# A fused decoder step on eight cores: squares of the MLP activations on ScalarE and VectorE, every MLP weight subtraction on VectorE

**Profiler page.** One profiled execution on the slowest core, in us unless ns is written; L12 is line 12 of the kernel. 1 busy time (PEld: TensorE's weight loads), 2 busy tenths in 40 slices (PEclk: granted clock), 3 DMA queues, 4 the chain that ended last, 5 costly groups with the idle time before them and its releaser, 6 DMA issues.

```text
span 290.9 us, 4009 instructions; the slowest of 8 cores (284.7 to 290.9 us)
## 1 busy us (share of the span) xinstructions
PE 256.8 (88%) x1532; PEld 197.9 (68%) x1532; DVE 205.9 (71%) x291; ACT 161.1 (55%) x238; POOL 128.0 (44%) x96
## 2 busy tenths in 40 slices
PE   7499997999599999998979998589679939999991
PEld 2499997899499988877958654355346526666660
DVE  0657829999987766637978668938936963887934
ACT  2594194832444138744816849447527726777713
POOL 3046332613310513306750324797765794346440
PEclk9789999999989999758999999979959968999999
DMA  5998974704000499920114739958957975999601
GB/s 121 290 327 246 301 292 151 251 0 158 0 0 2 150 279 310 344 117 0 39 35 144 224 130 341 326 217 311 296 159 261 323 241 164 341 315 314 238 0 41
DMA packets 10533, 56.74 MB, mean 195 GB/s; under 512 B 2122, under 2 KB 2122, under 8 KB 5074
## 3 DMA queue, kind: packets, MB, share of 16 engines
q1 hardware_dynamic: 9142, 52.72, 54.9%
q0 software_dynamic: 224, 2.36, 2.5%
q10 hardware_dynamic: 1148, 1.41, 1.7%
HBM read 55.55 MB, written 0.93 MB: 194 GB/s over the span
## 4 chain that ended last, share of the span: by engine, by line
PE 61%; DVE 14%; POOL 8%; DMA 7%; issue 5%; ACT 4%; SPq 1%; DVEq 0%; ACTq 0%
PE pair L1299 10%; PE pair L1301 9%; PE pair L1300 9%; PE pair L1231 8%; POOL us L484 8%; DMA wraw<-in_win 4%; DMA xw<-in_x 3%; PE pair L1287 2%; DVE cacc L874 2%; PE pair L1320 1%; PE pair L1503 1%; PE pair L1642 1%; PE pair L1443 1%; DVE low L1063 1%; DVE rk L911 1%
## 5 line engine op out<-in xcount | busy, mean ns | idle before, releaser
L1063 DVE TENSOR_TENSOR low<-slot,uhi 128x1024 fp32r<-128x1024 f32 x54 | 80.7, 1518 | 21.4 <-ACT uhi L518 21.2
L518 ACT ACTIVATE uhi<-slot 128x1024 fp32r<-128x1024 f32 x72 | 75.3, 1057 | 26.8 <-PE pair L1301 25.8
L476 POOL TENSOR_TENSOR low<-slot,uhi 128x1024 fp32r<-128x1024 f32 x18 | 47.3, 2626 | 49.1 <-ACT uhi L518 49.1
L1231 PE MATMUL pair<-xh,whi 128*128 128x260 f32 x128 | 37.6, 294 | 0.0
L1231 PE MATMUL pair<-xl,whi 128*128 128x260 f32 x128 | 36.8, 287 | 0.0
L1231 PE MATMUL pair<-xh,wlo 128*128 128x260 f32 x128 | 36.7, 287 | 0.0
L484 POOL TENSOR_TENSOR us<-ru 72x512 f32<-72x512 f32 x8 | 29.8, 3720 | 9.1 <-DVE ru L1193 9.1
L1299 PE MATMUL pair<-uhi,xg2H 128*72 128x512 f32 x64 | 27.2, 426 | 1.2 <-DVE xg2L L1168 1.1
L1301 PE MATMUL pair<-uhi,xg2L 128*72 128x512 f32 x64 | 26.9, 420 | 0.0
L1300 PE MATMUL pair<-low,xg2H 128*72 128x512 f32 x64 | 26.8, 418 | 0.0
L1299 PE MATMUL pair<-uhi,hidH 128*72 128x512 f32 x64 | 26.0, 406 | 0.0
(11 more groups left out here) (317 smaller groups left out, 514.5 us busy)
## 6 DMA issues: line engine op xcount, KB each, us to landing
slot<-in_str SPq DMA_DIRECT2D x40, 1024.0 KB, 7.7
wraw<-in_win SPq DMA_DIRECT2D x8, 512.0 KB, 7.6
xw<-in_x SPq DMA_DIRECT2D x4, 520.0 KB, 10.7
wuq<-in_wuq SPq DMA_DIRECT2D x1, 1152.0 KB, 14.2
con<-in_con SPq DMA_DIRECT2D x1, 524.0 KB
wuk<-in_wuk SPq DMA_DIRECT2D x1, 512.0 KB, 9.4
wuv<-in_wuv SPq DMA_DIRECT2D x1, 512.0 KB, 4.3
slot<-in_str SPq DMA_DIRECT2D x1, 512.0 KB, 8.1
```

What stands on the lines that cost most here:

```text
L476: pool.tensor_tensor(lows[s][:, b, :], slots[s][:, b, :, :].rearrange("p k n -> p (k n)"), uhi[j % N_HIGH][:].bitcast(f32), ALU.subtract). ...
L518: act.activation(uhi[j % N_HIGH][:], slots[s][:, b, :, :].rearrange("p k n -> p (k n)"), ACT.Copy).then_inc(sem("hi_ready"), 1)
L1063: dve.tensor_tensor(lows[s][:, b, :], slots[s][:, b, :, :].rearrange("p k n -> p (k n)"), uhi[j % N_HIGH][:].bitcast(f32), ALU.subtract).t ...
L1231: m = pe.matmul(pair[u][:, h, 0:HALF], a[g % 3][:, k, :], b[:, k, h * HALF:(h + 1) * HALF], start=k == 0 and q == 0, stop=k == KT - 1 and ...
```

**Starting point.**

- time, median of 3 runs (lowest, highest): 295.06 us (294.61, 295.73)
- span of the profiled execution, its slowest core (core 0): 290.9 us (the page gives no other time of this execution)
- spans of the eight cores: 284.7 to 290.9 us
- PE, PE weight load busy: 256.8, 197.9 us
- DVE, ACT, POOL busy: 205.9, 161.1, 128.0 us
- mean granted TensorE clock, cores 0 to 7: 0.927 to 0.951
- read from HBM by core 0: 55.55 MB

**Task.**

```
x = x + mixer_block(x)                      # attention heads and SSM heads, one output projection
h = rmsnorm(x, norm_mlp)                    # x / sqrt(mean(x*x) + 1e-6) * norm_mlp
u = relu(h @ w_up)                          # w_up 1024 x 4096
x = x + (u * u) @ w_down                    # w_down 4096 x 1024
y = rmsnorm(x, norm_final)
```

**Modification.**

1. `on_pool(j)` is true only for j < 8. GpSimd keeps the subtractions of units 3 and 7; the 16 of the MLP's units go to VectorE, in the units' order. `lows_of_dve(j)` gives TensorE the count to wait for.
2. ScalarE computes `ru = relu(up)` (`rectified`, line 750 of the changed kernel), behind the conversion of unit 16 + 4m. It waits for `blocks_done` of the group and, from m = 2, for the product that last read the buffer.
3. VectorE computes `us = max(up, 0) * ru` from PSUM and SBUF in one scalar_tensor_tensor (line 1184), in the place of the old rectification, and signals `up_squared`. TensorE's bank wait in `hidden_turned`'s loop is for `up_squared`.
4. The factor is no longer applied to the hidden values. Since relu(a f) squared is f squared times relu(a) squared for f > 0, the last residual becomes `x + f*f*down`, a scalar_tensor_tensor (line 1144). f*f = 1 / (mean + eps) is made on VectorE by three small chained operations (lines 1150 to 1152); the first root on ScalarE goes.
5. On VectorE `low(11)` stands between `low(10)` and `gained(1)`.

```diff
 def on_pool(j):
-    return j % 4 == 3
+    return j % 4 == 3 and j < J_UP
+
+def lows_of_dve(j):
+    return j + 1 - min(j + 1, J_UP) // 4
...
-            for j in range(3, N_UNIT, 4):
+            for j in range(3, J_UP, 4):
...
-                m = (j - J_UP - 7) // 4
-                if 0 <= m < 8:
-                    pool.wait_ge(sem("up_relu"), m + 1)
-                    if m >= 2:
-                        pool.wait_ge(sem("hid_tr"), m - 1)
-                    pool.tensor_tensor(us[m % 2][:], ru[m % 2][:], ru[m % 2][:], ALU.mult).then_inc(sem("up_squared"), 1)
...
+            def rectified(m):
+                act.wait_ge(sem("blocks_done"), S_UP + 4 * m + 4)
+                if m >= 2:
+                    act.wait_ge(sem("up_squared"), m - 1)
+                act.activation(ru[m % 2][:], bank(UP_BANK[m % 4])[0:NO, :], ACT.Relu).then_inc(sem("up_relu"), 1)
...
-            root(0)
             for j in range(J_UP + 6, N_UNIT):
                 unit_high(j)
+                m = (j - J_UP - 8) // 4
+                if (j - J_UP) % 4 == 0 and 0 <= m < 8:
+                    rectified(m)
...
+            def scaled_residual(h):
+                dve.scalar_tensor_tensor(half(xt, h), bank(2 + h)[0:NO, :], small[0:NO, 24:25], half(xt, h), ALU.mult, ALU.add
+                                         ).then_inc(sem("res_ready"), 1)
+
+            def inverse_mean_square():
+                dve.wait_ge(sem("res_squared"), 2)
+                link(dve.tensor_tensor(small[0:NO, 23:24], small[0:NO, 20:21], small[0:NO, 21:22], ALU.add))
+                link(dve.tensor_scalar(small[0:NO, 23:24], small[0:NO, 23:24], 1.0 / D, EPS, ALU.mult, ALU.add))
+                dve.reciprocal(small[0:NO, 24:25], small[0:NO, 23:24]).then_inc(sem("scale_ready"), 1)
...
             low(10)
+            low(11)
             gained(1)
             low(12)
-            summed(0)
+            inverse_mean_square()
             low(13)
-            inverse_root(0)
...
-                    dve.wait_ge(sem("blocks_done"), S_UP + 4 * m + 4)
-                    if m == 0:
-                        dve.wait_ge(sem("scale_ready"), 1)
+                    dve.wait_ge(sem("up_relu"), m + 1)
                     if m >= 2:
-                        dve.wait_ge(sem("up_squared"), m - 1)
-                    dve.tensor_scalar(ru[m % 2][:], bank(UP_BANK[m % 4])[0:NO, :], 0.0, small[0:NO, 24:25], ALU.max, ALU.mult
-                                      ).then_inc(sem("up_relu"), 1)
+                        dve.wait_ge(sem("hid_tr"), m - 1)
+                    dve.scalar_tensor_tensor(us[m % 2][:], bank(UP_BANK[m % 4])[0:NO, :], 0.0, ru[m % 2][:],
+                                             ALU.max, ALU.mult).then_inc(sem("up_squared"), 1)
...
-                residual(2 + h)
+                if h == 0:
+                    dve.wait_ge(sem("scale_ready"), 1)
+                scaled_residual(h)
...
-                        pe.wait_ge(sem("lo_dve"), j - j // 4 + 1)
+                        pe.wait_ge(sem("lo_dve"), lows_of_dve(j))
...
-                    pe.wait_ge(sem("up_relu"), m_ - 3)
+                    pe.wait_ge(sem("up_squared"), m_ - 3)
```

More of the change, by code:

```diff
@@ L782, in _ @@
             squared(3)
-            root(1)
+            act.wait_ge(sem("res_summed"), 1)
+            act.activation(small[0:NO, 22:23], small[0:NO, 22:23], ACT.Sqrt, bias=eps[0:NO], scale=1.0 / D
+                           ).then_inc(sem("res_root"), 1)
             act.wait_ge(sem("scale_ready"), 2)
@@ L1145, in residual @@
             def residual(h):
[L1147 to L1159, removed]
+                dve.tensor_tensor(half(xt, h), half(xt, h), bank(2 + h)[0:NO, :], ALU.add).then_inc(sem("res_ready"), 1)
+            def scaled_residual(h):
[6 more added lines that the diff above has]
+                dve.reciprocal(small[0:NO, 24:25], small[0:NO, 23:24]).then_inc(sem("scale_ready"), 1)
             def gained(h):
@@ L1206, in _ @@
                     dve.wait_ge(sem("blocks_done"), N_STREAM)
-                residual(2 + h)
+                if h == 0:
+                    dve.wait_ge(sem("scale_ready"), 1)
+                scaled_residual(h)
                 dve.wait_ge(sem("res_ready"), h + 3)
                 dve.tensor_tensor(half(yt, h), half(xt, h), half(gf, h), ALU.mult).then_inc(sem("y_gained"), 1)
-            summed(1)
-            inverse_root(1)
+            dve.wait_ge(sem("res_squared"), 4)
+            dve.tensor_tensor(small[0:NO, 22:23], small[0:NO, 20:21], small[0:NO, 21:22], ALU.add
+                              ).then_inc(sem("res_summed"), 1)
+            dve.wait_ge(sem("res_root"), 1)
+            dve.reciprocal(small[0:NO, 25:26], small[0:NO, 22:23]).then_inc(sem("scale_ready"), 1)
             dve.wait_ge(sem("y_gained"), 1)
```

**Effect.** Change in run time: -7.0%.

| | before | changed |
|---|---|---|
| time, all runs of this comparison | 294.66 us (median of 5, 293.89 to 295.73) | 272.28 and 274.68 us |
| span of the profiled execution, slowest core | 290.9 us (core 0) | 272.4 us (core 4) |
| spans of the eight cores | 284.7 to 290.9 us | 264.5 to 272.4 us |

The ratio of the times is **0.9301, with a 95% interval of 0.9207 to 0.9394**: 20.6 us off 294.66, or 274.1 us. Three more runs of the changed kernel (286.16 to 288.74 us) were disturbed, with cores 6 and 7 at a mean granted clock of 0.86 to 0.87 where the others had 0.94 to 0.98, and are left out.

What follows compares the result with a forecast made beforehand. TensorE was taken to be held up by late GpSimd squares and the slow matmuls after them: -20.7 us, +1.4 for the stream, +0.8 for the slowest core, -18.5 in sum; 276.6, forecast as 276.5 us, range 273.5 to 281.5.

Steps and rivals of the forecast that it cites:

- the rival to which I gave 0.25: MLP stage: the weight stream never limits TensorE, so the full 20.7 us are gained, 274.4 us; chance 0.25.
- the case of 0.57: MLP stage: the weight stream becomes the limit and takes back part of TensorE's gain; own range 274.5 to 281; chance 0.57.
- TensorE's gain: MLP stage: waits for GpSimd's square and slow matmuls behind them vanish; 108.4 us become 87.7, a gain of 20.7 us.
- The two blocking each other: GpSimd's square takes 6.38 us instead of 1.03 beside VectorE's work; VectorE's subtractions average 1514 ns instead of 1.21 us.
- The rival in which the 1514 ns stay: VectorE becomes the bound as its subtractions stay slow: only -9.7 us, 285.4; 0.13 together with stray misses.
- VectorE full but not the bound: Up projection: with 16 more subtractions VectorE needs 5.7 us a group against TensorE's 5.8; cost 0.
- ScalarE, head and tail: ScalarE's added relu costs 0; unit 11's earlier subtraction 0.2 at most, below nothing 0.2; last residuals +0.1 at most.
- The stream gives back 1.4 us: After 172 us, 28.8 MB of weights at 325 GB/s take 88.6 us, ending at 265.6 against TensorE's 264.2.
- 0.8 for the slowest core: Added 0.8 us to core 0's stream estimate, since the slowest of eight cores counts.
- The signs that I named for a stream at its limit: DMA share near 1.0 from 172 to about 260, ScalarE waiting several us for chunks, landing time over 10 us.
- The clock: Whole stage: granted clock 1.0 forecast; rival has stream pauses keep it at 1.2 GHz, 4 us slower, 299; chance 0.05.
- What lies around the span: Whole run: 4.2 us added to the forecast span, from median 295.06 against the profiled span 290.9.

**Why the prediction was right, and where it was wrong.**

The forecast was 276.5 us, and the ratio gives 274.1 of 294.66: inside the range, 2.4 us below the forecast. The way there was the rival to which I gave 0.25, not the case of 0.57 by which I had summed.

- **TensorE's gain.** Forecast -20.7 us, by a stretch of 87.7 instead of 108.4; measured 87.8 on core 4 and 87.9 on core 0, and -20.6 for core 0's stage. The mechanism (four waits and the slow matmuls behind them) was right, and so was the size, with a little luck: a transposition costs 0.22 us, not the estimated 0.3, and the other 371 steps 0.232, not 0.230, which cancel but for 0.1 us.
- **The two blocking each other.** Right, and shown by taking away either side: without GpSimd's subtractions VectorE's fall to 1274 ns, and with idle squares these take 4.1 us on the mean. The rival in which the 1514 ns stay is gone. Two readings were loose: the rows have 51 subtractions to be made shorter, 15 us rather than 60 x 0.3 = 18; and beside the square of 206.06 stood a hidden split too, and one more subtraction, begun 0.16 us before it.
- **VectorE full but not the bound.** Forecast 5.7 of 5.8 us a group; measured 5.51, mostly since start to start the product takes 0.60 where I had put 0.7 and the hidden split 0.36 where I had put its duration. Tripling it gave the waits that this arithmetic wants.
- **ScalarE, head and tail.** ScalarE's rectification took 590 ns on the mean (622 taken) and delays nobody. The head's 1.0 us wait stayed, as forecast at 0 ± 0.2, since GpSimd's interference with the last split went and one subtraction ahead of it came in. Putting that subtraction behind shows what this choice costs: 0.9 us of the stage, where the stream allows it.
- **The stream gives back 1.4 us, and 0.8 for the slowest core: this step was wrong.** It took core 0's 325 GB/s for the whole stage. The rate was 335 to 337, and by the prediction's own sum 28.8 MB then land after 86.0 us (at 335), at 258.0, and the stream would let TensorE end at 263.0, earlier than TensorE's own 264.2. The point at which the stream begins to cost lies at 28.8 MB in 87.2 us, 330 GB/s, between the two values. I had chosen the value of two gapless stretches of 16 and 20 us as if it were the stream's limit. The signs that I named for a stream at its limit all came (DMA share 0.99, ScalarE waiting 13.0 us, landing 10.4 us), but they don't tell "just enough" from "too little"; only a wait of TensorE's would have. What happened is, but for the 0.7 us of core 1, the rival in which the feed never limits: 274.4 forecast, and the ratios give 0.9301 x 295.06 = 274.4 and 0.9277 x 295.06 = 273.7 (272.2 to 275.2).
- The Trainium skill (DMA: Bandwidth & Descriptors, Specifications) has a core's share of HBM at about 358 GB/s, from which the prediction derived this same outcome, and which it set aside as the stretches of before averaged 310 to 325. The rows after it don't reach 358 either (343 to 345 where everything waits for the stream), yet the conclusion from it held, and the one from my rows did not.
- **The charge for the slowest core.** It had no ground of its own: each core gained 20 to 22 us in the stage, and which is slowest is settled before it: a late start of the stage goes with a low granted clock until then (0.89 on core 4, 0.92 on cores 0 and 3, 0.95 to 0.96 on the five cores that start before 170.3).
- **The clock.** It stayed at 1.00, as forecast. With one matmul of three it does fall, to 0.57 on the mean, so the rival's mechanism exists and needs a far hungrier TensorE.
- **What lies around the span.** 4.2 us were taken, from the median and one span; the changed kernel shows 274.68 - 272.4 = 2.3, and an execution of the kernel before 294.11 - 292.3 = 1.8. The profiled execution of before was thus one of the quicker ones, about 293. The forecast span of 272.4 us, equal to the measured one, is no merit: core 4 starts its stage 2.1 us after core 0, which made up for the 2.2 us (1.4 + 0.8) wrongly given back.

**What stays open.**

Why the stream runs at 314 to 321 GB/s in the first 24 us of this stage on six cores (330 and 335 on cores 7 and 4) and at 338 to 343 on all of them later. It isn't the demand, as it is 325 and 343 with TensorE starved, nor the number of chunks in flight, as it is 326 and 342 with six slots. Other traffic or the offset between the cores wasn't tried. Nor was what makes one core or another lose its clock before the stage, which now goes with the slowest core: the stage starts between 166.13 and 173.97. Open too is what lets a waiting square of GpSimd's in.

**What to carry to other kernels.**

A resource's limit is read where others wait for it; a short stretch in which it happens to run without a gap gives a value that may be some per cent low, and where two limits are that close, the break-even rate belongs beside the choice. Beside a row of two-input VectorE operations, a short GpSimd operation that reads SBUF may wait while several of them pass, so nothing that TensorE waits for should stand on it there, while work that nobody waits for may. Two edits against the same stall are not to be added: each was worth three quarters of the whole alone.

**What I had not expected of the hardware.**

A GpSimd operation of 1.04 us took up to 5.94 beside VectorE's subtractions, which lost only 0.25 us to it in the row from 204.31: the blocking is lopsided, and on GpSimd it lasts over several VectorE instructions. GpSimd's larger subtractions do hold VectorE up in turn, 1650 to 1878 ns on the mean where it is 1221 without them. And the stream's rate is not steady: on core 0, 321 GB/s in one stretch of 24 us and 342 in the next, with the same chunks, the same queue and a DMA share of 0.99 in both.
